# Linear attention on one core: squares summed by ScalarE at each copy, transposes by token halves, projection weights split in the same stage

### What is the reference?

```python
o = o_intra + o_inter                     # chunked linear attention, 4 heads, dv = 256
o = o.reshape(bsz, seq, GLA_HEADS, GLA_DV)
o = o * rsqrt(mean(o * o, axis=-1, keepdims=True) + EPS) * out_norm
o = o.reshape(bsz, seq, vd) * silu(r)
m = o @ w_o                               # 1024 x 1024
x = x + m
h = rmsnorm(x, ffn_norm)                  # then the router and the experts
```

### What was edited?

Ahead of each copy of a chunk output, ScalarE now reads the same PSUM bank with Square and sums it into `m.o_ss`, which lives across both stages. `gla_output` begins with the root, whose scale and bias take in the mean and EPS. The transposes go by halves of the tokens and use 8 banks: the first half starts after 4 tiles, and the low parts of it are interleaved with the gating of the last tiles. The split of the first half of the projection weights moves from the start of `back_and_logits` to the end of `gla_output`.

```diff
@@ gla_chunks, ScalarE
-                act.activation(v[:, i * 2 + s, h * GDV:(h + 1) * GDV], psO[:, j % 2, 0:GDV], ACT.Copy).then_inc(o_copied, 1)
+                o = v[:, i * 2 + s, h * GDV:(h + 1) * GDV]
+                act.activation(o, psO[:, j % 2, 0:GDV], ACT.Square, accum_out=m.o_ss[:, i * 2 + s, h:h + 1])
+                act.drain()
+                act.activation(o, psO[:, j % 2, 0:GDV], ACT.Copy).then_inc(o_copied, 1)
@@ gla_output
-        ps = ctx.enter_context(nc.psum_tensor("ps_yT", [P, 4, HALF], F32))
+        ps = ctx.enter_context(nc.psum_tensor("ps_yT", [P, 8, HALF], F32))
+        at = lambda n: (n % KT, slice(n // KT * HALF, (n // KT + 1) * HALF))
...
         def _(act):
-            sum_squares(act, None, squared, junk, summed)
-            inverse_rms(act, None, ss[:, :], root[:, :], None, GDV, squares, roots)
+            act.wait_ge(eps_made, 1)
+            act.activation(root[:, :, :], m.o_ss[:, :, :], ACT.Sqrt, scale=1.0 / GDV, bias=eps[:, 0:1]).then_inc(roots, 1)
             for t in range(TT):
                 act.wait_ge(r_arrived[t], 16)
                 act.activation(r[:, t, :], r[:, t, :], ACT.Silu).then_inc(gated, 1)
-            high_from_banks(act, yT[0], gain, ps, ps_ready, high_made)
+            for n in range(2 * KT):
+                k, cols = at(n)
+                act.wait_ge(ps_ready, n + 1)
+                act.activation(R(yT[0](k)[:, cols]), ps[:, n % 8, :], ACT.Copy, scale=gain(k)).then_inc(high_made, 1)
+            for i in range(2):
+                m.ring.make_high(act, 2 * GLA_BACK + i)
...
         def _(dve):
-            sum_squares(None, dve, squared, junk, summed)
...
-            low_from_banks(dve, yT[0], yT[1], gain, ps, ps_free, high_made)
+            for t in range(TT):
+                gate(t)
+                if t > TH:
+                    low(2 * (t - TH - 1))
+                    low(2 * (t - TH - 1) + 1)
+            for n in range(2 * (TH - 1), 2 * KT):
+                low(n)
+            for i in range(2):
+                m.ring.make_low(dve, 2 * GLA_BACK + i)
...
         def _(pe):
-            transposes(pe, m, o, lambda e: e.wait_ge(normed, TT), ps, ps_ready, ps_free)
+            for n in range(2 * KT):
+                k, half = n % KT, n // KT
+                if k == 0:
+                    pe.wait_ge(normed, TH * (half + 1))
+                if n >= 8:
+                    pe.wait_ge(ps_free, n - 7)
+                for j in range(4):
+                    last = pe.transpose(ps[:, n % 8, j * P:(j + 1) * P], o[:, 4 * half + j, k * P:(k + 1) * P], m.ident[:, :])
+                last.then_inc(ps_ready, 1)
@@ back_and_logits, ScalarE and VectorE
-            for i in range(2):
-                m.ring.make_high(act, 2 * first + i)
...
-            for i in range(2):
-                m.ring.make_low(dve, 2 * first + i)
```

More of the change, by code:

```diff
@@ L897, in _ @@
             over_units(pe, step)
+GLA_BACK = 6
 def gla_output(nc, m, a):
     o, r, yT = m.b3, m.b4, (by_tile(m.b1), by_tile(m.b2))
+    TH = TT // 2
     with ExitStack() as ctx:
@@ L905, in gla_output @@
         sb = lambda n, s, d=F32: ctx.enter_context(nc.sbuf_tensor(n, s, d))
-        ss, root, inv = sb("o_ss", [P, TT * GH]), sb("o_root", [P, TT * GH]), sb("o_inv", [P, TT * GH])
-        junk = sb("o_squares", [P, 2, GDV])
-        squared = [(o[:, t, h * GDV:(h + 1) * GDV], ss[:, t * GH + h:t * GH + h + 1]) for t in range(TT) for h in range(GH)]
+        root, inv, eps = sb("o_root", [P, TT, GH]), sb("o_inv", [P, TT, GH]), sb("o_eps", [P, 1])
         row = VEC["gla_out_norm"][0]
         gain = lambda k: m.cols[:, row + k % (GDV // P):row + k % (GDV // P) + 1]
-        ps = ctx.enter_context(nc.psum_tensor("ps_yT", [P, 4, HALF], F32))
-        summed, squares, roots, gated = (sem(n) for n in ("o_summed", "o_meaned", "o_rooted", "gated"))
-        normed, ps_ready, ps_free, high_made = sem("o_normed"), sem("yT_ready"), sem("yT_free"), sem("yT_high")
+        ps = ctx.enter_context(nc.psum_tensor("ps_yT", [P, 8, HALF], F32))
+        eps_made, roots, gated, normed = sem("o_eps_made"), sem("o_rooted"), sem("gated"), sem("o_normed")
+        ps_ready, ps_free, high_made = sem("yT_ready"), sem("yT_free"), sem("yT_high")
         r_arrived = [sem(f"r_arrived{t}") for t in range(TT)]
         block = ctx.enter_context(nc.Block())
+        at = lambda n: (n % KT, slice(n // KT * HALF, (n // KT + 1) * HALF))
         @block.sync
@@ L928, in _, with gate @@
                 act.activation(r[:, t, :], r[:, t, :], ACT.Silu).then_inc(gated, 1)
-            high_from_banks(act, yT[0], gain, ps, ps_ready, high_made)
+            for n in range(2 * KT):
[4 more added lines that the diff above has]
+                m.ring.make_high(act, 2 * GLA_BACK + i)
         @block.vector
         def _(dve):
-            sum_squares(None, dve, squared, junk, summed)
[L934 to L937, removed]
+            dve.memset(eps[:, :], EPS).then_inc(eps_made, 1)
+            dve.wait_ge(roots, 1)
+            dve.reciprocal(inv[:, :, :], root[:, :, :])
+            dve.drain()
+            def gate(t):
                 dve.wait_ge(gated, t + 1)
@@ L940, in _, with low @@
                     cols = slice(h * GDV, (h + 1) * GDV)
-                    ins = dve.scalar_tensor_tensor(o[:, t, cols], o[:, t, cols], inv[:, t * GH + h:t * GH + h + 1], r[:, t, cols],
+                    ins = dve.scalar_tensor_tensor(o[:, t, cols], o[:, t, cols], inv[:, t, h:h + 1], r[:, t, cols],
                                                    ALU.mult, ALU.mult)
                 ins.then_inc(normed, 1)
-            low_from_banks(dve, yT[0], yT[1], gain, ps, ps_free, high_made)
+            def low(n):
+                k, cols = at(n)
+                dve.wait_ge(high_made, n + 1)
+                dve.scalar_tensor_tensor(R(yT[1](k)[:, cols]), ps[:, n % 8, :], gain(k), rounded(yT[0](k)[:, cols]),
+                                         ALU.mult, ALU.subtract).then_inc(ps_free, 1)
+            for t in range(TT):
[7 more added lines that the diff above has]
+                m.ring.make_low(dve, 2 * GLA_BACK + i)
         @block.tensor
         def _(pe):
-            transposes(pe, m, o, lambda e: e.wait_ge(normed, TT), ps, ps_ready, ps_free)
+            for n in range(2 * KT):
[7 more added lines that the diff above has]
+                last.then_inc(ps_ready, 1)
 def project_back(nc, m, a, acts, resid, resid_src, first, ahead, sections, sums, gate=None):
@@ L2884, in program @@
             constants(nc, m, a)
[L2885 to L2888, removed]
+            with nc.sbuf_tensor("o_ss", [P, TT, GH], F32) as m.o_ss:
+                with nc.sbuf_tensor("log_gates", [P, GH, T], F32) as m.gates, nc.sbuf_tensor("resets", [P, T], F32) as m.resets:
+                    gla_projections(nc, m, a)
+                    gla_chunks(nc, m, a)
+                gla_output(nc, m, a)
         with nc.cleanup_on_exit():
             with nc.sbuf_tensor("logits", [P, TT, GROUPS + EXPERTS], F32) as m.logits:
-                back_and_logits(nc, m, a, (by_tile(m.b1), by_tile(m.b2)), x, 6)
+                back_and_logits(nc, m, a, (by_tile(m.b1), by_tile(m.b2)), x, GLA_BACK)
                 router(nc, m, a)
```

### What does the profiler show before the change?

How to read it: one execution, slowest core, us unless ns; L and a number is a source line. 1 busy time by engine, 2 the same in 40 slices (tenths; PEclk the granted TensorE clock), 3 DMA queues, 4 the chain that set the end, 5 groups by cost and what they waited for, 6 DMA issues and landing times. The chain is left out here.

```text
span 2740.3 us, 30483 instructions
## 1 busy us (share of the span) xinstructions
PE 2292.6 (84%) x11009; PEld 1620.2 (59%) x11009; DVE 1173.5 (43%) x2165; ACT 753.6 (28%) x1216; POOL 119.5 (4%) x169
## 2 busy tenths in 40 slices
PE   5999965896777878739999778797999895899897
PEld 4688732673222323216888446576888684788685
DVE  4321077554111111144343665546666424566623
ACT  3221135210000000046221135512444211444311
POOL 0000000003111111100000000000000000000000
PEclk9999988996998999969999989998999998999998
DMA  4011301447999999943123200044233323222322
GB/s 147 30 46 46 107 16 62 169 144 289 418 418 414 411 413 405 405 142 140 46 84 127 97 30 11 1 161 152 93 92 92 108 92 123 77 92 92 107 92 85
DMA packets 157526, 416.26 MB, mean 152 GB/s; under 512 B 21505, under 2 KB 66792, under 8 KB 141056
## 3 DMA queue, kind: packets, MB, share of 16 engines
q1 hardware_dynamic: 139968, 371.04, 36.4%
q0 software_dynamic: 17472, 44.10, 4.7%
HBM read 389.61 MB, written 45.38 MB: 159 GB/s over the span
## 5 line engine op out<-in xcount | busy, mean ns | idle before, releaser
L2619 PE MATMUL ps_up<-big_rounded,weight_ring_rounded 128*128 128x512 f32 x2112 | 495.8, 397 | 19.1 <-DVE weight_ring_rounded L2503 19.1
L2619 PEld LDWEIGHTS ps_up<-big_rounded,weight_ring_rounded 128*128 128x128 f32 x2112 | 399.9, 189 | 114.6 <-issue 10.1
L1417 PE MATMUL ps_hid<-big,gatheredT 128*64 128x512 f32 x1024 | 258.0, 662 | 80.4 <-DMA big<-in_moe_w_dram 79.1
L2742 PE MATMUL ps_down<-weight_ring_rounded,hidden_rounded 128*128 128x512 f32 x1056 | 250.5, 400 | 24.1 <-DVE weight_ring_rounded L2503 24.1
L2503 DVE TENSOR_TENSOR weight_ring_rounded<-weight_ring,weight_ring_rounded 128x1024 fp32r<-128x1024 f32 x132 | 160.4, 1223 | 236.0 <-ACT weight_ring_rounded L2497 234.4
L2742 PEld LDWEIGHTS ps_down<-weight_ring_rounded,hidden_rounded 128*128 128x128 f32 x1056 | 202.4, 192 | 72.2 <-DVE weight_ring_rounded L2503 25.0
L1417 PEld LDWEIGHTS ps_hid<-big,gatheredT 128*64 128x64 f32 x1024 | 89.8, 152 | 247.8 <-issue 246.0
L2497 ACT ACTIVATE weight_ring_rounded<-weight_ring 128x1024 fp32r<-128x1024 f32 x132 | 138.3, 1056 | 234.8 <-DMA weight_ring<-in_w_down_dram 173.7
L360 PE MATMUL ps_mix_in<-big_rounded,weight_ring_rounded 128*128 128x512 f32 x768 | 179.5, 395 | 0.0
L360 PE MATMUL ps_gla_in<-weight_ring_rounded,big_rounded 128*128 128x512 f32 x768 | 178.6, 395 | 0.0
L315 DVE TENSOR_TENSOR weight_ring_rounded<-weight_ring,weight_ring_rounded 128x2048 fp32r<-128x2048 f32 x30 | 68.4, 2289 | 245.4 <-ACT weight_ring_rounded L310 245.3
(11 more groups left out here) (416 smaller groups left out, 2753.4 us busy)
## 6 DMA issues: line engine op xcount, KB each, us to landing
big<-in_moe_w_dram SPq DMA_DIRECT2D x192, 1024.0 KB, 20.4
weight_ring<-in_w_up_dram SPq DMA_DIRECT2D x176, 256.0 KB, 3.0
weight_ring<-in_w_down_dram SPq DMA_DIRECT2D x88, 256.0 KB, 2.8
ada_piece<-in_w_ada_dram POOLq DMA_DIRECT2D x32, 512.0 KB, 4.1
weight_ring<-in_gla_w_in_dram SPq DMA_DIRECT2D x12, 1024.0 KB, 5.0
weight_ring<-in_w_in_dram SPq DMA_DIRECT2D x12, 1024.0 KB, 6.6
big<-in_x_dram SPq DMA_DIRECT2D x16, 512.0 KB, 9.0
contribution_now<-contributions SPq DMA_DIRECT2D x16, 512.0 KB, 4.9
```

The lines of the kernel that those rows point to most:

```text
L1417: last = pe.matmul(B.psU[rows_of_half(h), s, :].rearrange("p (w n) -> p w n", w=2), B.xT[s][:, k, rows_of_half(h)], m.w13[u][:, :, k, :], ...
L2619: last = pe.matmul(ps[:, 4 * s + n, :], R(weights[i][:, k, c * P:(c + 1) * P]), R(m.hT[j](2 * q + k)), start=(q == k == i == j == 0), stop ...
L2742: last = pe.matmul(ps[:, t, c, :], u[i][:, k, t * P:(t + 1) * P], R(weights[j][:, c, :]), start=(k == i == j == 0), stop=(k == FT - 1 and ...
```

### How fast was the old version?

| what | us |
|---|---|
| median of the timed runs | 2742.57 |
| profiled execution, its own time / its span | 2742.95 / 2740.3 |
| TensorE matmul busy | 2292.6 (84%) |
| last copy of a chunk output (starts / ends) | 447.53 / 447.91 |
| first and second square on ScalarE in `gla_output` start | 448.23 / 448.82 |
| table load before the root, before the silu (each) | 1.28 |
| last low part of `gla_output` ends | 487.36 |
| first instruction of ScalarE in `back_and_logits` starts | 488.49 |
| first matmul of `back_and_logits` starts | 494.98 |
| its first matmul with the second half of the weights starts | 513.26 |

### What was expected?

A serial ScalarE and VectorE chain was taken to set the projection's start: gating near 455.1, low parts to 478.5, split to 484.6, first matmul near 486 instead of 495. The 9 us gained gave 2733.5 us, range 2729 to 2739.

### Did it help?

Run time stayed within half a per cent, down by 0.35%.

The kernel after takes 2734.47 us (median of 20 runs, 2729.41 to 2740.27) against 2744.44 us (median of 20 runs of the kernel before). The ratio is 0.9965, with a 95% interval of 0.9959 to 0.9971: by the ratio 9.6 us less, between 8.0 and 11.3 (the two medians lie 9.97 apart). The profiled execution has a span of 2735.7 us, at 2737.61 us for its own time. Its span is only 4.6 us shorter than the span before; single executions of either kernel lie up to 6 us from their median, so what the change did is read from the stretch where it acts.

What follows compares the result with a forecast made beforehand.

Steps and rivals of the forecast that it cites:

- The sum: From last chunk output to projection: gating near 455.1, low parts end near 478.5, split until about 484.6, first matmul near 486.
- The chain between the stages sets the start of everything behind it.: Before the projection: a serial ScalarE and VectorE chain sets TensorE's first matmul; what it loses should leave the end, 9 us.
- ScalarE's squares hide in the chunk loop: Chunk loop: each copy gets about 0.6 us of square and drain, yet the 32 steps stay as they are.
- The rival: Chunk loop: added work lengthens each of 32 steps by 0.6 us, 19 lost against 9 gained, 2752 us; slower by over 0.2%: 0.06.
- Only the last copy is exposed, 0.6 us.: End of the chunk stage: only the last copy pushes the stage's end back, by 0.6 us, to about 448.9.
- The arrival of the gate rules the start of the gating: Output stage: first gate tile lands 5.2 us after issue, near 454, so gating starts near 455.1 instead of 461.6.
- VectorE then sets 23.4 us of gating and low parts.: Output stage: VectorE limits, 12.8 us of gating and 10.6 of low parts, without the earlier gap, end near 478.5.
- The weight split only changes its stage: After the low parts: ScalarE's 1.9 us and VectorE's 4.5 us follow until about 484.6; next stage 1.1 us later.
- The second half of the weights keeps about 1 us of slack.: Projection: second weight half has about 1 us of slack left, was 5.8; perhaps nothing given back, called the doubtful part.

### Why was the prediction right, and the term that it mis-sized?

The forecast was 2733.5 us, 9 us less than before, with a chance of 0.83 for faster by over 0.2%; measured were 2734.47 us, 9.6 us less (8.0 to 11.3), which is 0.35%. The main cause of the outcome is the removal of the squares from the output stage. From the start of the last chunk-output matmul to that of the first projection matmul, where TensorE has only transposes to do, 47.95 us became 37.23. With the squares alone moved that stretch was 40.88 us, 7.07 less; with everything but the squares it was 44.10, 3.85 less; the two add to the whole within 0.2 us. The times alone wouldn't rank the two: 2740.65 and 2740.76 us, 4 us less than before each (1.1 to 6.6 and 1.9 to 7.4).

That the forecast lies within 1 us of the result is in part luck. The sum left out 1.7 us of gain, and it started from 2742.57 us, a median of 3 runs that 20 runs put at 2744.44; the two nearly cancel.

**The chain between the stages sets the start of everything behind it.** Right for the start: nothing of TensorE's work lies in that stretch but the transposes, and the first projection matmul moved from 494.98 to 486.31. That all of the gain leaves the end is shown only within the noise: 10.7 us of the stretch against 9.6 of the time (8.0 to 11.3), and with the squares alone moved 7.1 against 4.0 (1.1 to 6.6). From the first projection matmul to the end single executions took 2245.4 to 2249.4 us.

**ScalarE's squares hide in the chunk loop, since it idles 0.5 to 2 us before its copies and a bank is wanted only two steps later.** Right, and tested from both sides. The rival, 0.6 us lost in each of 32 steps and a time of 2752 us, falls. The 31 intervals between the first reads of the chunk outputs add up to 85.03 us without squares, to 84.96 with one per copy where the clock stayed at its upper level (the kernel with its first three gate tiles loaded a stage earlier), and even two per copy left the time at 2735.8 us. The tightest place, 0.52 us of idle time behind the exponentials, is just filled by one square of 0.54 us; a second makes ScalarE's read 0.47 us late there, and the lag is caught up in the next step. The trace after showed the last chunk output 2.05 us later than before, which looks like their price and isn't: 0.8 us of it was there before the stage's first output, and about 1.2 came up while TensorE was at its lower clock: 0.5 ahead of the first read, where 0.50 was granted over 2.3 us against 0.74 over 1.8 us before, and 0.7 in the intervals, with 0.61 granted in the longest of them. The same sum of intervals, 85.75 us, came up with no square in the program.

No table load is in the loop either, where Square and the exponentials alternate; from the first chunk output to the projection the trace has them only before the root and the silu, 1.28 us each. That agrees with the Trainium skill, "ScalarE activation tables: per-element evaluation and per-set limits", section "What a function is on this engine": functions of one set need no switch, those of different sets are one load of 1283 ns apart.

**Only the last copy is exposed, 0.6 us.** Right: 0.52.

**The arrival of the gate rules the start of the gating: 455.1 us, 6.2 behind its first load.** Right in its mechanism and size: 6.37 behind the first load (457.16, as the load itself came 1.9 us later than forecast, for the reasons above). Each silu waited for its tile, 1.28 us apart, while the loads ran at 377 GB/s (452 to 463 us). Loading the first three tiles a stage earlier brought the 6.37 down to 4.02. The squares had taken 9.4 us of that stage (448.23 to 457.65), and the two table loads stand in it before and after, so 7.0 us is what their removal could give before the gate's arrival took over.

**VectorE then sets 23.4 us of gating and low parts.** Right: 23.29, against 25.78 before, where it waited 1.93 us for the first high part. With the gate loaded early TensorE made the last 32 transposes at 0.55 granted instead of 0.69; they and the high parts behind them then set the end, and this part took 23.82.

**The weight split only changes its stage: its 1.9 us on ScalarE and 4.5 on VectorE stand in full behind the last low part, then 1.1 to the next stage.** This is the step that missed, and it isn't a matter of the small slip in its sum (478.5, 1.9 and 4.5 make 484.9, where the prediction has 484.6; with 1.1 that gives the forecast 486). ScalarE's first high part needs nothing from VectorE, and ran at 478.75, beside VectorE's last low parts, which ended at 480.45. The term was 7.5 us from the last low part to the projection, and it measured 5.86. With the split put back alone it was 7.60 again. So the overlap gave about 1.7 us that the sum had left out, and the stretch 10.7 us instead of 9.

**The second half of the weights keeps about 1 us of slack.** Right: it was ready at 503.91 and wanted at 505.26, 1.35 us, against 5.8 before. TensorE took 18.95 us for the three tiles before it, 18.28 before the change: not a wait, as TensorE was busy all the time, but a granted clock of 0.50 in the first 4 us where it had 0.60. The windows of the kernel before and of the kernel after (time, then busy PE, PEld, DVE, ACT and POOL with counts, granted clock, DMA share, GB/s):

```profile
494.98:499.00 4.02, 4.02 (x11) 3.22 (x12) 0.00 (x0) 0.44 (x1) 0.00 (x0) 0.60 1.01 400
```

```profile
486.31:490.40 4.09, 4.08 (x10) 3.22 (x11) 0.06 (x1) 0.00 (x0) 1.25 (x2) 0.50 0.65 220
```

So 0.7 us were given back, where the prediction said that perhaps nothing would be. By the Trainium skill, "TensorE: Matmul & The Clock Gate", section "What's actually happening", the clock follows how busy the engine has been of late; both traces agree, as each of these starts comes behind more than 8 us of idle. What makes the lower level last longer in the one than in the other isn't shown.

### What carries over to other kernels?

A statistic can ride on the copy that makes its data, on an engine that idles there, if what that engine frees is wanted later than the added time; check it by doubling the added work, which shows a lag that is caught up apart from one that isn't. Sum such a stretch by the point at which the next wait takes over (here the first tile of a load of 4 MB), not by the work removed. And work moved across a stage boundary is worth what each of its engines can overlap there: look at the engines one by one, not at their sum.

### What was not expected of the hardware?

TensorE's clock fell to its lower level (1.2 of 2.4 GHz) within the chunk loop, in which it is busy for 69 of 86 us, in five of the eight traces and not in the others, near 402 us in two of them and near 381 in three: 0.61 granted over 4.4 us in the kernel after, 0.74 over 6.5 us in the one without squares, and 1.00 over all 31 intervals before. A matmul of 256 columns took 0.63 us instead of 0.38 there, and one interval of the loop 1.3 us more. Two traces of one execution each can so differ by a microsecond in a loop that nobody touched.

An earlier start can be given back the same way: with the gating 2.35 us earlier, the last 32 transposes ran at 0.55 granted instead of 0.69 and took 6.64 us instead of 5.38, and of the 2.35 us 1.10 were left.
